# Packed key weights, another order of the front's chains, a fifth weight place and bias rows by GpSimd in an eight-core encoder layer

### Which function is being tuned?

```python
mod = silu(c) @ w_ada + b_ada                    # w_ada: 1024 x 6144
sh1, sc1, g1, sh2, sc2, g2 = split(mod, 6)
h = rms_norm(x, g_norm1) * (1 + sc1) + sh1
a_in, b_in, q, k, v, qi, ki, wi, gl = split_cols(h @ w_in)
a = a_in[:, :1024] * sigmoid(a_in[:, 1024:])
y_a = silu(layer_norm(causal_dwconv(a))) @ w_pa
u, vg = split(gelu(b_in), 2)
y_b = (u * spatial_gate(layer_norm(vg))) @ w_pb
score = sum_h wi_h * relu(qi_h @ ki.T)           # the 256 best visible keys are kept
y_c = attention(rms_norm(q), rms_norm(k), v, score) @ w_pc
g = sigmoid(gl)                                  # three gates
m = g[0] * y_a + g[1] * y_b + g[2] * y_c
x = x + g1 * (m @ w_o)
h2 = rms_norm(x, g_norm2) * (1 + sc2) + sh2
x = x + g2 * (square(relu(h2 @ w_1 + b_1)) @ w_2 + b_2)   # w_1: 1024 x 4096
```

### What was edited?

It does six things. A tenth weight matrix, `w_kvi`, holds the 584 columns of k, v, ki and wi side by side, and each of eight transfers moves a row tile of 128 of its rows; the transfers wait for the first row scale and the first split rather than for row tiles. In the front's order, tile 2 is turned ahead of the last quarters of tiles 0 and 1, shaped by both engines before tile 3's rows are squared, and the modulation's sums go to VectorE or earlier places. Tile 1's second half is shaped by ScalarE. In the feed-forward part a fifth place, `GATES`, lies over the gates' memory and is free after the merge (`m_ok` 4); `W1_0`, `W1_3`, `W2_4` and `W2_7` go there, and `W2_1`, `W1_5` and `W2_6` to `TAIL`. The rows of `b_1` are loaded by GpSimd's queue instead of SyncE's. In attention, one `values` step goes ahead of `probs_by_key`, and the idle turns of TensorE at the start are 24 instead of 12.

```diff
 SIDE = RING
-EARLY, TAIL, MIDDLE = SIDE + 1, SIDE + 2, SIDE + 3
+EARLY, TAIL, MIDDLE, GATES = SIDE + 1, SIDE + 2, SIDE + 3, SIDE + 4
 FIXED = {"ada2": 0, "ada3": EARLY, "KV": 1, "KI": 2, "ada0": 0, "ada1": 0, "QI": 0} | dict.fromkeys(("Q0", "GT1", "V0", "U0"), SIDE) \
-    | dict.fromkeys(("W1_2", "W1_4", "W1_6", "W2_7"), TAIL) | {"PA1": MIDDLE}
+    | dict.fromkeys(("W2_1", "W1_5", "W2_6"), TAIL) \
+    | dict.fromkeys(("W1_0", "W1_3", "W2_4", "W2_7"), GATES) | {"PA1": MIDDLE}
...
-    place, turn, prior, last, turns, at = {}, {}, {}, {}, {MIDDLE: 1}, 1
+    place, turn, prior, last, turns, at = {}, {}, {}, {}, {MIDDLE: 1, GATES: 4}, 1
     for n in STREAM:
...
     w_ada, b_ada = given("w_ada", (D, 6 * D)), given("b_ada", (6 * D,))
-    w_in = given("w_in", (D, C_GL + 3 * D))
+    w_in, w_kvi = given("w_in", (D, C_GL + 3 * D)), given("w_kvi", (D, KVI))
     w_dw, w_s, g_k = given("w_dw", (CONV_W, D)), given("w_s", (KT, P, P)), given("g_k", (DH,))
...
     views = {n: by_rows(w) for n, w in (("w_in", w_in), ("w_pa", w_pa), ("w_pb", w_pb), ("w_pc", w_pc), ("w_o", w_o))}
-    v_ada, v_1 = by_rows(w_ada), by_rows(w_1)
+    v_ada, v_1, v_kvi = by_rows(w_ada), by_rows(w_1), by_rows(w_kvi)
     v_2 = w_2.rearrange("(j k p) c -> j p k c", p=P, k=CB // P)
...
         gate_a = put("gate_a", [P, 3, 2, CB], over=o_g)
+        late = put("late", [P, KT * CB], over=o_g)
+        late_lo = put("late_lo", [P, KT * CB], F32R, over=o_g)
         lnv_a = put("lnv_a", [P, 2, D], over=o_g)
...
         w_ld = [sem(f"w_ld{s}") for s in range(TAIL + 1)]
-        w_ld.append(w_ld[EARLY])
+        w_ld += [w_ld[EARLY], w_ld[SIDE]]
         x_ld = [sem(f"x_ld{t}") for t in range(SLOTS + 1)]
...
         def block_at(place):
-            return ring[:, place, :] if place < RING else {SIDE: side, EARLY: ada_early, TAIL: tail, MIDDLE: middle}[place]
+            return ring[:, place, :] if place < RING else {SIDE: side, EARLY: ada_early, TAIL: tail, MIDDLE: middle, GATES: late}[place]
...
         def lower_at(place):
-            return ring_lo[:, place, :] if place < RING else {TAIL: tail_lo, MIDDLE: middle_lo}[place]
+            return ring_lo[:, place, :] if place < RING else {TAIL: tail_lo, MIDDLE: middle_lo, GATES: late_lo}[place]
...
                 elif name in ("KV", "KI"):
-                    sp.wait_ge(x_ld[TILES[0 if name == "KV" else 1]], 16)
+                    sp.wait_ge(*((sq_ok, 1) if name == "KV" else (xk_lo, 1)))
                     for piece in (0, 1) if name == "KV" else (2, 3):
-                        on = slice(2 * piece, 2 * piece + 2)
-                        kv_done, ki_done = (kvi_ld[piece],) * 2 if piece < PIECES - 1 else (w_ld[PLACE["KV"]], w_ld[PLACE["KI"]])
-                        sp.dma_start(kvi[:, on, 0:KI_AT], views["w_in"][:, on, C_K:C_K + KI_AT]).then_inc(kv_done, 16)
-                        sp.dma_start(kvi[:, on, KI_AT:KVI], views["w_in"][:, on, C_KI:C_KI + KIW]).then_inc(ki_done, 16)
+                        done = (kvi_ld[piece],) * 2 if piece < PIECES - 1 else (w_ld[PLACE["KV"]], w_ld[PLACE["KI"]])
+                        for k in range(2):
+                            sp.dma_start(kvi[:, 2 * piece + k, :], v_kvi[:, 2 * piece + k, :]).then_inc(done[k], 16)
                     return
...
                     sp.wait_ge(pv_mm, ITEMS)
+                elif PLACE[name] == GATES:
+                    sp.wait_ge(m_ok, 4)
                 elif PLACE[name] == TAIL:
...
                     sp.dma_start(dist_s[:, :], dist_smp).then_inc(dist_ld, 16)
-                if name.startswith("W1"):
-                    j = int(name[3:])
-                    if j < 2:
-                        sp.wait_ge(pv_mm, ITEMS)
-                    else:
-                        sp.wait_ge(f_ok_a, j - 1)
-                    sp.dma_start(b1_a[:, j % 2, :], spread(b_1[CB * j:CB * (j + 1)])).then_inc(b1_ld[j % 2], 16)
                 load(name)
...
                 pool.dma_start(b1_b[strip(j)], strips(spread(b_1, STRIP), j)).then_inc(res_ld, 16)
+            for j in range(NFF):
+                wait(pool, f_ok_a, j - 1)
+                pool.dma_start(b1_a[:, j % 2, :], spread(b_1[CB * j:CB * (j + 1)])).then_inc(b1_ld[j % 2], 16)
...
             front, third, last_quarter = range(KT // 2), range(KT // 2, KT - 2), range(KT - 2, KT)
-            idle_turns(12, 6)
+            idle_turns(24, 6)
             pe.wait_ge(sel_ok, 1)
...
             ada_product(1, "ada3", 4)
+            pe.wait_ge(h_eva, 2)
+            ada_columns(1, 6, 0)
             pe.wait_ge(xk_lo, 2)
-            pe.wait_ge(h_eva, 2)
-            tile_steps(1, front, lambda k: ada_columns(1, 6, 0) if k == 1 else None)
-            idle_turns(3, 4)
+            tile_steps(1, front)
             pe.wait_ge(xk_lo, 3)
...
             tile_steps(1, third)
+            rows_by_channel(2)
             tile_steps(0, last_quarter)
             tile_steps(1, last_quarter)
-            rows_by_channel(2)
             ada_product(2, "ada0", 6)
...
                     logits(s)
+                if s == ITEMS:
+                    values(s - 2)
                 if 0 <= s - 1 < ITEMS:
                     probs_by_key(s - 1)
-                if 0 <= s - 2 < ITEMS:
+                if 0 <= s - 2 < ITEMS and s != ITEMS:
                     values(s - 2)
...
+            def second_half_scaled(n):
+                act.wait_ge(mod1_ok, 2)
+                for k in range(KT // 2, KT):
+                    ins = nc.scalar.activation(hk[TILES[n]][:, k, :], cols2(4 + 2 * (n % 2))[:, P * k:P * (k + 1)], ACT.Copy,
+                                               scale=gain1[:, k, 0:1])
+                ins.then_inc(h_evd, 1)
...
             keys_high(1, front)
-            ada_sums(1, 4)
             key_weights_high(2)
             keys_high(0, back_half)
+            second_half_scaled(1)
             keys_high(1, back_half)
+            row_scale(2)
             key_weights_high(3)
-            row_scale(2)
+            channels(2)
+            keys_high(2)
             row_scale(3)
...
             for i in range(1, SLOTS + 1):
-                if i < SLOTS:
+                if 1 < i < SLOTS:
                     channels(i + 1)
...
-            def shift_sums(i):
+            def modulation_sums(i):
                 dve.wait_ge(ada_mm, i + 2)
...
             normalised(1)
+            modulation_sums(0)
             keys_low(1, front)
...
             keys_low(0, back_half)
-            channels(1)
             keys_low(1, back_half)
+            normalised(2)
             key_weights_low(3)
...
-            normalised(2)
-            normalised(3)
             b_k, b_v, b_ki, b_wi = (bias_kv[:, a:b] for a, b in ((0, V_AT), (V_AT, KI_AT), (KI_AT, KI_AT + IDIM), (KI_AT + IDIM, KVI)))
...
+            channels(2)
             tile_out(0)
-            for i in range(1, SLOTS + 1):
+            keys_low(2)
+            tile_out(1)
+            normalised(3)
+            modulation_sums(1)
+            normalised(4)
+            for i in range(2, SLOTS + 1):
                 if i == 3:
...
                 tile_out(i)
-                if i in (1, 2):
-                    shift_sums(i)
+                if i == 2:
+                    modulation_sums(i)
...
     rows.append(np.zeros(P * (R_PAD - R_N), np.float32))
-    shared |= {"vectors": np.concatenate([v.reshape(-1, P) for v in rows]),
+    w_in = shared["w_in"]
+    shared |= {"w_kvi": np.concatenate([w_in[:, C_K:C_K + KI_AT], w_in[:, C_KI:C_KI + KIW]], axis=1), "vectors": np.concatenate([v.reshape(-1, P) for v in rows]),
                "cache_v": np.ascontiguousarray(cache_v[0, 0]).reshape(PAST, NKV * DH), "cache_conv": np.ascontiguousarray(cache_conv[0, 0])}
```

### Where does the old version spend its time?

How to read it: one execution, slowest core, us unless ns; L and a number is a source line. 1 busy time by engine, 2 the same in 40 slices (tenths; PEclk the granted TensorE clock), 3 DMA queues, 4 the chain that set the end, 5 groups by cost and what they waited for, 6 DMA issues and landing times.

```text
span 586.9 us, 11986 instructions; the slowest of 8 cores (573.6 to 586.9 us)
## 1 busy us (share of the span) xinstructions
PE 544.5 (93%) x5029; PEld 398.9 (68%) x5029; DVE 430.0 (73%) x931; ACT 264.2 (45%) x473; POOL 41.9 (7%) x73
## 2 busy tenths in 40 slices
PE   2887999999999999999899999999889979999986
PEld 2676899953555556564556787787775768888875
DVE  3354576347999998997777985878885758777785
ACT  2443553324411122342354465598646336666533
POOL 0000000302001021001212110301200000000000
PEclk9897999899999999999999999999999989999999
DMA  7986825198566699968755754968677696789921
GB/s 221 302 252 168 253 101 144 37 299 276 159 181 196 167 280 324 308 198 231 237 173 194 262 189 147 320 211 278 173 250 265 162 302 224 282 284 294 317 113 39
DMA packets 58547, 129.35 MB, mean 220 GB/s; under 512 B 3460, under 2 KB 5076, under 8 KB 58493
## 3 DMA queue, kind: packets, MB, share of 16 engines
q1 hardware_dynamic: 53709, 114.32, 62.3%
q0 software_dynamic: 4496, 14.06, 7.6%
q10 hardware_dynamic: 288, 0.20, 0.2%
HBM read 127.06 MB, written 1.51 MB: 219 GB/s over the span
## 4 chain that ended last, share of the span: by engine, by line
PE 68%; DMA 21%; ACT 5%; DVE 3%; issue 2%; SPq 1%; POOL 0%; ACTq 0%; DVEq 0%
PE ps L659 15%; PE ps L778 8%; DMA ring<-w 7%; PE ps L877 7%; PE ps L674 6%; PE ps L879 6%; PE ps L878 6%; DMA x_in<-x_keys 5%; DMA w_row<-w_ada 5%; PE ps L655 4%; PE ps L666 4%; DMA ring<-w_o 2%; PE ps L720 2%; PE ps L919 1%; DMA kvi<-w_in 1%
## 5 line engine op out<-in xcount | busy, mean ns | idle before, releaser
L1363 ACT ACTIVATE hi<-ring 128x1024 fp32r<-128x1024 f32 x88 | 90.7, 1056 | 57.9 <-PE ps L879 55.6
L2007 DVE TENSOR_TENSOR ring_lo<-ring,hi 128x1024 fp32r<-128x1024 f32 x88 | 103.2, 1220 | 5.0 <-ACT hi L1363 2.8
L1988 DVE SCALAR_TENSOR_TENSOR conv<-apad,wdwT,conv 128x166 f32<-128x166 f32 x240 | 73.8, 386 | 0.0
L659 PE MATMUL ps<-ring,h_own 128*128 128x512 f32 x144 | 63.8, 597 | 0.0
L659 PEld LDWEIGHTS ps<-ring,h_own 128*128 128x128 f32 x144 | 26.7, 190 | 33.6 <-issue 33.5
L1945 DVE TENSOR_SCALAR_CACHE_REDUCE rel<-score,cand 128x1024 f32<-128x1024 f32 x31 | 39.6, 1279 | 1.1
L778 PE MATMUL ps<-kvi_hi,x_hi 128*128 128x256 f32 (+2 forms) x144 | 34.3, 321 | 6.6 <-DVE hk_lo L1794 5.7
L877 PE MATMUL ps<-hi,t_hi 128*128 128x512 f32 x88 | 35.6, 404 | 1.7 <-DVE ring_lo L2007 1.3
L878 PE MATMUL ps<-hi,t_lo 128*128 128x512 f32 x88 | 34.6, 393 | 0.0
L778 PE MATMUL ps<-kvi_lo,x_hi 128*128 128x256 f32 (+2 forms) x144 | 32.2, 306 | 0.0
L778 PEld LDWEIGHTS ps<-kvi_hi,x_hi 128*128 128x128 f32 x144 | 23.3, 200 | 10.9 <-DVE hk_lo L1794 8.1
(11 more groups left out here) (458 smaller groups left out, 1113.2 us busy)
## 6 DMA issues: line engine op xcount, KB each, us to landing
ring<-w_in SPq DMA_DIRECT2D x13, 2048.0 KB, 14.6
ring<-w SPq DMA_DIRECT2D x12, 2048.0 KB, 15.0
ring<-w_ada SPq DMA_DIRECT2D x7, 2048.0 KB, 11.5
side<-w_in SPq DMA_DIRECT2D x4, 2048.0 KB, 11.6
w_row<-w_ada POOLq DMA_DIRECT2D x16, 512.0 KB, 8.9
tail<-w SPq DMA_DIRECT2D x4, 2048.0 KB, 13.1
x_in<-x_keys SPq DMA_DIRECT2D x8, 512.0 KB, 12.5
ring<-w_pb SPq DMA_DIRECT2D x2, 2048.0 KB, 10.5
```

The costliest lines, as they stand in the source:

```text
L659: last = nc.tensor.matmul(out, stationary(k), weights(k), start=(k == 0), stop=(k == n - 1))
L1363: nc.scalar.activation(hi[piece][:, :], block_at(at)[:, PIECE * piece:PIECE * (piece + 1)], ACT.Copy).then_inc(hi_ok, 1)
L1988: ins = nc.vector.scalar_tensor_tensor(conv[:, k, :], line, tap, conv[:, k, :], ALU.mult, ALU.add)
L2007: nc.vector.tensor_tensor(lower_at(at)[:, on], block_at(at)[:, on], hi[piece][:, :].bitcast(F32), ALU.subtract).then_inc(lo_ok, 1)
```

### How fast was the old version?

| | |
|---|---|
| median of 3 runs | 585.5 us (585.46 to 586.28) |
| the profiled execution's own time | 588.81 us |
| its span, slowest core (4) | 586.9 us |
| spans of cores 0 to 7 | 582.6, 577.5, 582.4, 577.6, 586.9, 577.0, 583.8, 573.6 us |
| TensorE busy (PE) | 544.5 us, 93% of the span |
| VectorE, ScalarE, GpSimd busy | 430.0, 264.2, 41.9 us |
| moved by DMA | 129.35 MB, mean 220 GB/s |

### Faster or slower?

Change in run time: -0.69%.

The changed kernel takes 584.3 us in the median where the kernel before took 588.08 us in the same session; the ratio is 0.9931, with a 95% interval of 0.9903 to 0.9959. That is faster by about 4 us, where 9.5 us (a ratio of 576.0 / 585.5 = 0.984) had been forecast, and the measured time lies above the range of 571.0 to 581.5 us. Set against the 585.5 us from which the forecast started, the slow end of that range is a ratio of 0.993, and the measured ratio lies there. Executions in which one die was held at a lower clock are left out of every comparison; three of the experiments had too few others for an interval, and of one profile only cores 0 to 3 are used for that reason.

A forecast was written before the change was run, and what follows sets the result against it. TensorE, busy for 93% of the span, was taken to set the pace, so its idle and low-clock time counts. 5 + 4 + 0.5 = 9.5 us off 585.5 us gave 576.0 us, range 571.0 to 581.5 us.

The forecast's parts named there:

- 5 us in the front: Front: about 3 us of wait and 2.9 us of low clock go, about 1 us returns as waiting; 5 us gained.
- 4 us in the feed-forward part: Feed-forward part: a fifth place lets loads run one block further ahead, bias rows stop holding the queue; 4 us expected.
- 0.5 us elsewhere: Attention's swap and the rest: under 1 us, entered in the sum as 0.5 us.
- the third tile's wait and its low clock would go: Front: shaping the third tile earlier removes about 3 us of waiting for hk_lo and 2.9 us of low clock.
- only 1 us of this would come back as waiting: Front: about 1 us of the gain returns as waiting for ada0 or ada1, whose loads start only a little earlier.
- holding the key weights back would give 1 us at most: First modulation product, which waits 5.2 us: its weights land sooner, but the same bytes must follow; 1 us at most.

### Why was the prediction right in direction and wrong in size?

The forecast was 9.5 us: 5 us in the front, 4 us in the feed-forward part and 0.5 us elsewhere. The measured ratio of 0.9931 is worth about 4 us.

**The main cause.** From the slowest core of the profile before to that of the profile after, the feed-forward part became 5.0 us shorter and the front not at all. The front's gain was lost there to new waits of TensorE for blocks of modulation weights, for `ada1` above all, and to the low clock that follows such waits. The slowest core ended the front at 116.3 us before and at 117.3 us after; over all cores the front ended at 114.7 us in the mean before (111.4 to 117.9 us) and at 112.6 us after (107.5 to 118.1 us). With two edits made to the changed kernel, the key weights issued at their old time and `ada1` in a place of its own, it ended at 107.0 to 110.2 us on all eight cores, 108.2 us in the mean. So 2.1 us of the front's gain arrived in the mean and 4.4 us more were held back. With `ada1`'s place alone it ended at 107.4 to 110.6 us on four cores, with the old time of the key weights alone at 112.9 us in the mean, so it is the place that counts most. Each of these figures is of one execution; with the old front and only the feed-forward part and attention changed, the mean was 116.6 us.

The front's edits are not worth nothing, however: alone they brought the kernel to 0.9936 (0.9894 to 0.9978) of its time before, the feed-forward and attention edits alone to 0.9921 (0.9873 to 0.9968), and all together to 0.9931. Why the two do not add is not shown; the intervals are too wide to say how far they do. What lifting the waits is worth in the kernel's time is known from two executions only, at about 0.978 of before.

**That the third tile's wait and its low clock would go: right.** TensorE's wait for `hk_lo`, 4.0 to 7.5 us by core before, is 0.2 us at most on any core after, and from the product with `ada0` to that with `ada1` the mean fell from 15.7 to 11.9 us.

**That only 1 us of this would come back as waiting: the step that failed.** The prediction saw that the loads of `ada0` and `ada1` "only start a little earlier", and sized the consequence at 1 us. For `ada0` TensorE indeed waits for nothing, but for `ada1` it waits 1.7 us in the mean and 3.7 us at most, and for `ada3`, which the sum did not have, 2.4 us in the mean where it had been 0.3 us. In the changed kernel `ada1` is issued when the product with `ada0` has freed the place, at 50.27 us on core 2, and lands 11.05 us later; TensorE, which now gets there sooner, waits 2.9 us on that core. Its next sixteen matmuls then took 3.62 us instead of 1.93 us at a granted clock of 0.83 over the ten microseconds around. With `ada1` in its own place the product took 1.92 us without a wait.

**The clock was counted as a gain only.** The low level was seen in the rows of before as something that the change removes, not as something that any new wait can bring. On core 2 after, TensorE waited 3.06 us for `ada3`, and the clock was 0.70 from 25 to 42 us, partly at 2.4 and partly at 1.2 GHz. With TensorE kept on the identity instead of waiting there, no core's clock fell there, and the step from `ada3` to `ada0` took 15.1 us on all cores instead of 18.6 to 19.4 us on the three worst. Without the wait the clock did not fall; but the length of the wait alone does not decide it: core 5 waited 2.2 us and lost the clock for 10.3 us, while with the key weights issued at their old time core 7 waited 2.8 us and kept it. The Trainium skill, "TensorE: Matmul & The Clock Gate", section "HAM oscillation — how this bites in real kernels", describes the same sequence, a wait for DMA after which the next products start slow; core 2's trace agrees with it, with 2.71 and 3.62 us for sixteen matmuls behind a wait against 1.93 us without, while core 1 waited 2.0 us for `ada3` and took 1.92 us.

**That holding the key weights back would give 1 us at most: it gave nothing in the end.** The front's first matmul came at 22.3 us in the mean instead of 24.0 us, but the product with `ada3` at 29.2 us instead of 28.8 us, since its weights landed at 29.2 us instead of 28.6 us. The 1.7 us became a wait; the forecast had remarked that the same bytes must follow. The first matmul's time goes with the clock: before, all eight cores waited 3.3 to 5.3 us for `ada2` and had a low clock within the first 21 us; after, twelve more idle turns fill most of that wait, and only one core had it. With the key weights issued at their old time and the turns kept, five cores had it and started at 24.2 to 24.9 us, the other three at 22.6 to 23.0 us. No run varied the turns alone, so their share is open.

With the key weights at their old time no low clock was left between 25 and 50 us, but the wait for `ada1` grew, and the ratio to the kernel before was 0.9905 (0.9841 to 0.9968), not to be told from that of the change.

**The feed-forward part, 4 us: right.** From its first product to the end the mean fell from 135.2 to 132.0 us, and on the slowest core of either profile from 137.3 to 132.3 us. With this part and attention's swap alone the kernel was at 0.9921 (0.9873 to 0.9968) of its time before, and the part took 130.7 to 130.9 us on every core, where it had been 132.1 to 137.8 us. TensorE's waits for feed-forward weights, 5.1 us on the slowest core before, are gone; what the fifth place and the bias rows' other queue each gave was not taken apart.

**What the sum left out.** Between the front's end and the feed-forward part the mean rose by 1.3 us, from 330.2 to 331.5 us. No run took that apart, and it stays open whether the change causes it: in the traces of five other versions of the kernel, of one execution each, the stage took 329.6 to 333.1 us in the mean.

### What carries over to other kernels?

When a chain is shortened, ask of every load on it what starts it: a load that waits for the use of its place moves only as far as that use, and the time saved turns into a wait behind it. Price a new wait of TensorE with the matmuls after it at the lower clock, here 1.7 us for sixteen of them, and on the slowest core, not on the mean. A place that is empty at that time can be worth more than a better order: here the fifth place's memory, unused in the front, let `ada1` be issued 15 us sooner (at 35.38 us instead of 50.27 us, on the slowest core of each) and land 6 us sooner (at 55.31 us instead of 61.32 us).

### What did the runs show that had not been expected?

Cores that run the same program come out with very different clocks: after the change, cores 1, 3 and 7 kept the full clock up to 100 us, while cores 2, 5 and 6 lost 10.2 to 13.7 us of it from about 30 us on, and their spans differ by up to 11 us (571.1 to 582.2 us). With the key weights issued at their old time and `ada1` in a place of its own, the spans lay within 8.3 us (569.5 to 577.8 us).

Filling a wait with idle matmuls can cost more than it saves: twenty turns of the identity ahead of the product with `ada3` took about 4.4 us, where the waits that they stood in for were 1.3 to 3.7 us, and the product began at 30.7 to 33.5 us, without a wait, where it began at 28.2 to 30.4 us with one. They had been sized at 2.6 us from a row of 12 matmuls in 1.58 us; but the trace shows a turn as two matmuls, so those were six turns, and twenty would be 5.3 us at that rate, an estimate.
